# Differential-attention scores from turned key weights instead of from computed keys

## What was changed

The "KD" blocks are gone. Per head d the stream carries two units "KT" with the turned key weights of that head: the same bytes. TensorE multiplies them, in plain fp32 straight from `raw`, with the core's own queries: 8 matmuls a half, weights 128 x 128 and 64 moving columns each. The product (128 queries-and-sides by 2048) is split into `qk_hi` and `qk_lo` by ScalarE and VectorE, and 48 fp32r matmuls of 512 columns with `h_hi`/`h_lo` give the scores of a head, right after its last unit. A KT unit is not split, and its buffer comes free when TensorE is through with it. One more gate block ("G", 1) moves ahead of the end of the key stage; differential logits, exp and scaling of a head move to a few halves behind its scores; nsa steps are 5/2 halves apart instead of 8/3 and begin 5 halves behind the key stage instead of 11.

```diff
-GATES_EARLY = 1
+GATES_EARLY = 2
-STREAM = ([("C", 0, 3)] + mixed_stream([("C", 0, 1), ("K", 0, 4), ("V", 0, 4), ("KD", 0, 4), ("KD", 1, 4)], _own)
+STREAM = ([("C", 0, 3)]
+          + mixed_stream([("C", 0, 1), ("K", 0, 4), ("V", 0, 4)],
+                         [("Q", 2, 4), ("W1", 0, 4), ("Q", 3, 4), ("W1", 1, 4)])
+          + mixed_stream([("KT", d, 2) for d in range(DH)], [("Q", 0, 4), ("Q", 1, 4)] + [("G", n, 4) for n in range(GATES_EARLY)])
...
-    def diff_at(d):
-        return KV_END + 3 + 2 * d
     def nsa_at(u):
-        return KV_END + 11 + 8 * u // 3
+        return KV_END + 5 + 5 * u // 2
...
+        elif kind == "KT":
+            for part, half in enumerate(KT_HALVES[n]):
+                put(act, half + 3, "qk_hi", (n, part))
+                put(dve, half + 3, "qk_lo", (n, part))
+            put(pe, e, "d_scores", n)
+            last = n == DH - 1
+            put(dve, e + (3 if last else 4), "d_z", n)
+            put(dve, e + (3 if last else 5), "d_logits", n)
+            put(act, e + (4 if last else 6), "d_exp", n)
+            put(dve, e + (4 if last else 7), "d_scale", n)
...
     for d in range(DH):
-        h = diff_at(d)
-        put(pe, h, "d_scores", d)
-        put(dve, h + 3, "d_scores", d)
-        put(act, h + 4, "d_exp", d)
-        put(dve, h + 4, "d_scale", d)
-        put(pe, h + 5, "d_fold", d)
-        put(act, h + 8, "a_hi", d)
-        put(dve, h + 8, "a_lo", d)
+        h = KV_END + (6 if d == DH - 1 else 1 + d)
+        put(pe, h, "d_fold", d)
+        put(act, h + 3, "a_hi", d)
+        put(dve, h + 3, "a_lo", d)
...
+            def slot_read(u):
+                if HALF_OF[2 * u][0][0] == "KT":
+                    sp.wait_ge(half_done, 2 * u + 2)
+                else:
+                    sp.wait_ge(lo_ready, SPLIT_NO[2 * u + 1] + 1)
...
+            def keys_of_heads(b, u, part):
+                d = b[1]
+                if d == 0:
+                    if part == 0:
+                        pe.wait_ge(turn_used, TAKEN_NO["Q", 3] + 1)
+                    pe.wait_ge(acc_free[part], len(KV))
+                else:
+                    pe.wait_ge(qk_lo_ready, NT * (d - 1) + part + 1)
+                c0 = part % 2 * HALF
+                for a in range(4):
+                    for side in range(2):
+                        c = c0 + (2 * a + side) * P
+                        t = mm(acc[part][:, a * P + side * OWN:a * P + (side + 1) * OWN], raw[u % RAW][:, c:c + P],
+                               q_t[:, NH + 2 * d + side, :], start=True, stop=True)
+                return t
...
             def d_scores_step(d):
-                for side in range(2):
-                    t = mm(acc[d % 2][side * OWN:(side + 1) * OWN, :], q_t[:, NH + 2 * d + side, :], kd_t[:, 2 * d + side, :],
-                           start=True, stop=True)
+                for kt in range(KT):
+                    if kt % 4 == 0:
+                        pe.wait_ge(qk_lo_ready, NT * d + kt // 4 + 1)
+                    for step, (q, h) in enumerate(((qk_lo, h_hi), (qk_hi, h_lo), (qk_hi, h_hi))):
+                        t = mm(misc[:, :], q[:, kt, :], h[:, kt, :], start=kt == 0 and step == 0, stop=kt == KT - 1 and step == 2)
                 t.then_inc(d_scores_done, 1)
...
+            def qk_lo_step(arg):
+                d, part = arg
+                v.wait_ge(qk_hi_ready, NT * d + part + 1)
+                V.tensor_tensor(qk_lo[:, tiles4(part), :], acc[part][:, :].rearrange("p (k n) -> p k n", k=4),
+                                qk_hi[:, tiles4(part), :].bitcast(F32), ALU.subtract).then_inc(qk_lo_ready, 1)
+            def d_z_step(d):
+                v.wait_ge(d_scores_done, d + 1)
+                V.tensor_tensor(zd[d][:, :], misc[:, :], roots[:, :], ALU.mult).then_inc(d_raw_ready, 1)
```

More of the change, by code:

```diff
@@ L71, in mixed_stream @@
     return pieces
-GATES_EARLY = 1
+GATES_EARLY = 2
 GATES_RAW = 5
-_own = [("Q", 2, 4), ("W1", 0, 4), ("Q", 3, 4), ("W1", 1, 4), ("Q", 0, 4), ("Q", 1, 4)] + [("G", n, 4) for n in range(GATES_EARLY)]
-STREAM = ([("C", 0, 3)] + mixed_stream([("C", 0, 1), ("K", 0, 4), ("V", 0, 4), ("KD", 0, 4), ("KD", 1, 4)], _own)
+STREAM = ([("C", 0, 3)]
+          + mixed_stream([("C", 0, 1), ("K", 0, 4), ("V", 0, 4)],
+                         [("Q", 2, 4), ("W1", 0, 4), ("Q", 3, 4), ("W1", 1, 4)])
+          + mixed_stream([("KT", d, 2) for d in range(DH)], [("Q", 0, 4), ("Q", 1, 4)] + [("G", n, 4) for n in range(GATES_EARLY)])
           + [("G", n, 4) for n in range(GATES_EARLY, GATES_RAW)]
@@ L90 @@
 HALVES = len(HALF_OF)
+KT_HALVES = [[h for h, (b, _part) in enumerate(HALF_OF) if b == ("KT", d)] for d in range(DH)]
 UNITS = HALVES // 2
-TURNED = ("C", "K", "KD")
+SPLIT = [half for half, (b, _part) in enumerate(HALF_OF) if b[0] != "KT"]
+SPLIT_NO = {half: n for n, half in enumerate(SPLIT)}
+TURNED = ("C", "K")
 KV = [b for b in BLOCKS if b[0] in TURNED + ("V",)]
-OWNED = [b for b in BLOCKS if b[0] not in TURNED + ("V", "PX")]
+OWNED = [b for b in BLOCKS if b[0] not in TURNED + ("V", "PX", "KT")]
 KV_NO = {b: n for n, b in enumerate(KV)}
@@ L100 @@
 TILES = 2 * PAIRS
-KV_END = LAST["KD", 1]
+KV_END = LAST["KT", DH - 1]
 TILES_OF = {"UN": NH, "UD": 2 * DH, "FO": FT}
@@ L173, in schedule @@
     for d in range(DH):
-        h = diff_at(d)
-        put(pe, h, "d_scores", d)
-        put(dve, h + 3, "d_scores", d)
-        put(act, h + 4, "d_exp", d)
-        put(dve, h + 4, "d_scale", d)
-        put(pe, h + 5, "d_fold", d)
-        put(act, h + 8, "a_hi", d)
-        put(dve, h + 8, "a_lo", d)
-    assert h + 8 < FIRST["PX", 0]
+        h = KV_END + (6 if d == DH - 1 else 1 + d)
+        put(pe, h, "d_fold", d)
+        put(act, h + 3, "a_hi", d)
+        put(dve, h + 3, "a_lo", d)
+    assert h + 3 < FIRST["PX", 0]
     for u in range(TILES):
@@ L283, in build @@
         v_n = at("v_n", [P, NT, 2 * NG * HD], R_KV + 8 * KB)
-        kd_t = at("kd_t", [P, 2 * DH, S], R_KV + 32 * KB)
+        qk_hi = at("qk_hi", [P, KT, P], R_KV + 32 * KB, F32R)
+        qk_lo = at("qk_lo", [P, KT, P], R_KV + 40 * KB, F32R)
         y_hl = at("y_hl", [P, KT, DH, P], R_KV + 16 * KB, F32R)
@@ L310, in build @@
         cbias = at("cbias", [NC_, NH, OWN], MISC + 13 * KB)
-        top = [MISC + 15 * KB]
+        zd = [at(f"zd{d}", [P, S], MISC + (15, 17, 9, 11)[d] * KB) for d in range(DH)]
+        top = [MISC + 19 * KB]
         def small(name, shape, dt=F32):
@@ L379, in build @@
         d_bias_landed, gain_landed = sem("d_bias_landed"), sem("gain_landed")
-        d_scores_done, d_z_ready, d_p_exp, d_p_scaled = sem("d_scores_done"), sem("d_z_ready"), sem("d_p_exp"), sem("d_p_scaled")
+        qk_hi_ready, qk_lo_ready, d_scores_done = sem("qk_hi_ready"), sem("qk_lo_ready"), sem("d_scores_done")
+        d_raw_ready, d_z_ready, d_p_exp, d_p_scaled = sem("d_raw_ready"), sem("d_z_ready"), sem("d_p_exp"), sem("d_p_scaled")
         a_done, a_hi_ready, a_lo_ready = sem("a_done"), sem("a_hi_ready"), sem("a_lo_ready")
@@ L417, in _ @@
         def _(sp):
+            def slot_read(u):
[3 more added lines that the diff above has]
+                    sp.wait_ge(lo_ready, SPLIT_NO[2 * u + 1] + 1)
             def unit(u):
                 if u >= RAW:
-                    sp.wait_ge(lo_ready, 2 * (u - RAW + 1))
+                    slot_read(u - RAW)
                 sp.dma_start(raw[u % RAW][:, :], stream[u]).then_inc(w_landed[u % RAW], 16)
@@ L476, in _ @@
                                bass.AP(bias_d.tensor, side * w, [[1, OWN], [2 * w, PAIRS], [1, S]])).then_inc(bias_landed, 16)
-            pool.wait_ge(half_done, KV_END + 1)
+            pool.wait_ge(d_scores_done, DH)
             pool.dma_start(gain_row[:, :], bass.AP(mix_gain.tensor, 0, [[0, P], [1, DM]])).then_inc(gain_landed, 16)
@@ L655, in d_scores_step @@
                 if d == 0:
[L656 to L660, removed]
-                for side in range(2):
-                    t = mm(acc[d % 2][side * OWN:(side + 1) * OWN, :], q_t[:, NH + 2 * d + side, :], kd_t[:, 2 * d + side, :],
-                           start=True, stop=True)
+                    pe.wait_ge(kvc_ready, 2)
+                else:
+                    pe.wait_ge(d_raw_ready, d)
+                for kt in range(KT):
[3 more added lines that the diff above has]
+                        t = mm(misc[:, :], q[:, kt, :], h[:, kt, :], start=kt == 0 and step == 0, stop=kt == KT - 1 and step == 2)
                 t.then_inc(d_scores_done, 1)
@@ L669, in d_fold_step @@
                     pe.wait_ge(fold_ready, 1)
+                    pe.wait_ge(qk_lo_ready, NT * DH)
                 pe.wait_ge(d_p_scaled, d + 1)
-                if d > 0:
-                    pe.wait_ge(a_lo_ready, d)
+                if d >= 2:
+                    pe.wait_ge(a_lo_ready, d - 1)
                 for kt in range(NT):
-                    t = mm(acc[2][:, kt * OWN:(kt + 1) * OWN], p[d % 2][:, kt * P:(kt + 1) * P], fold[:, :], start=True, stop=True)
```

(84 more changed lines are left out.)

## The computation

```python
h = rms_norm(x, norm_mix_g[l])                 # x: 512 x 2048
proj = h @ w_in[l]
(..., q_d, k_d, v_d, g_m) = jnp.split(proj, SPLIT_POINTS, axis=-1)
q_d = q_d.reshape(B, S, DIFF_HEADS, 2, HD)     # 4 heads, 2 sides, 128 wide
k_d = k_d.reshape(B, S, DIFF_HEADS, 2, HD)
# per head, q1,k1 and q2,k2 being the two sides
a1 = masked_softmax(q1b @ k1.T * scale + bias, mask)
a2 = masked_softmax(q2b @ k2.T * scale + bias, mask)
a = a1 - lam * a2
```

## Baseline

| | |
|---|---|
| median of 3 runs | 972.59 us |
| profiled execution, its time | 970.35 us |
| span of its slowest core | 968.5 us |
| spans of all cores | 960.1 to 968.5 us |
| PE, DVE, ACT busy | 87%, 72%, 64% |
| DMA | 279.45 MB, 289 GB/s mean |
| TensorE granted clock, mean by core | 0.974 to 0.984 |

### One profiled run, no edit

How to read it: one execution, slowest core, us unless ns; L and a number is a source line. 1 busy time by engine, 2 the same in 40 slices (tenths; PEclk the granted TensorE clock), 3 DMA queues, 4 the chain that set the end, 5 groups by cost and what they waited for, 6 DMA issues and landing times.

```text
span 968.5 us, 10000 instructions; the slowest of 8 cores (960.1 to 968.5 us)
## 1 busy us (share of the span) xinstructions
PE 844.5 (87%) x3792; PEld 626.0 (65%) x3792; DVE 699.8 (72%) x772; ACT 617.1 (64%) x751; POOL 7.7 (1%) x17
## 2 busy tenths in 40 slices
PE   7999999999999999998878788877788787777875
PEld 6688888888887778776755465555455555444543
DVE  3665574444547987888888887887787778877775
ACT  3665453433445876877767776777777677666764
POOL 1000000010000000000000000000000000000000
PEclk8999999999999999999899989999999999999998
DMA  8985647579458868999999999999999999999994
GB/s 258 334 271 196 212 169 227 186 180 319 172 186 273 282 240 277 312 323 337 299 331 334 338 303 334 335 343 338 339 338 344 328 339 342 336 328 341 338 318 141
DMA packets 39855, 279.45 MB, mean 289 GB/s; under 512 B 4659, under 2 KB 4659, under 8 KB 7168
## 3 DMA queue, kind: packets, MB, share of 16 engines
q1 hardware_dynamic: 38592, 273.76, 85.1%
q0 software_dynamic: 1216, 5.06, 2.1%
HBM read 278.22 MB, written 0.58 MB: 288 GB/s over the span
## 4 chain that ended last, share of the span: by engine, by line
PE 40%; DMA 37%; DVE 13%; ACT 7%; issue 2%; SPq 1%; DVEq 0%; ACTq 0%
DMA raw<-in_stream 37%; PE acc L499 22%; DVE w_lo L1012 11%; PE ob L550 9%; ACT w_hi L800 6%; PE acc L529 2%; PE ob L511 2%; PE tw L634 1%; PE acc L732 1%; PE acc L700 1%; DVE fu L1255 0%; PE acc L662 0%; DVE sums L1243 0%; PE misc L597 0%; DVE y_hl L1142 0%
## 5 line engine op out<-in xcount | busy, mean ns | idle before, releaser
L1012 DVE TENSOR_TENSOR w_lo<-raw,w_hi 128x1024 fp32r<-128x1024 f32 x504 | 601.0, 1221 | 205.9 <-ACT w_hi L800 204.5
L800 ACT ACTIVATE w_hi<-raw 128x1024 fp32r<-128x1024 f32 x504 | 512.7, 1052 | 255.0 <-DMA raw<-in_stream 141.7
L550 PE MATMUL ob<-w_lo,h_hl 128*128 128x512 f32 x352 | 156.5, 445 | 55.7 <-DVE w_lo L1012 52.1
L550 PEld LDWEIGHTS ob<-w_lo,h_hl 128*128 128x128 f32 x352 | 67.3, 191 | 119.6 <-DVE w_lo L1012 110.2
L550 PE MATMUL ob<-w_hi,h_hl 128*128 128x512 f32 x352 | 141.0, 401 | 0.0
L499 PE MATMUL acc<-h_hi,w_lo 128*128 128x512 f32 x256 | 101.8, 398 | 7.3 <-DVE h_lo L1019 5.9
L550 PE MATMUL ob<-w_lo,f_hl 128*128 128x512 f32 x176 | 79.0, 449 | 30.4 <-DVE w_lo L1012 30.3
L499 PE MATMUL acc<-h_lo,w_hi 128*128 128x512 f32 x256 | 100.2, 391 | 0.0
L499 PE MATMUL acc<-h_hi,w_hi 128*128 128x512 f32 x256 | 100.2, 391 | 0.0
L550 PE MATMUL ob<-w_lo,own_hl 128*128 128x512 f32 x192 | 80.4, 419 | 0.1
L550 PEld LDWEIGHTS ob<-w_lo,f_hl 128*128 128x128 f32 x176 | 33.5, 190 | 66.6 <-DVE w_lo L1012 62.3
(11 more groups left out here) (200 smaller groups left out, 809.6 us busy)
## 6 DMA issues: line engine op xcount, KB each, us to landing
raw<-in_stream SPq DMA_DIRECT2D x248, 1024.0 KB, 8.4
raw<-in_stream SPq DMA_DIRECT2D x8, 512.0 KB, 9.9
x_nat<-in_x_rows SPq DMA_DIRECT2D x2, 2048.0 KB, 37.8
x_t<-in_x_turned SPq DMA_DIRECT2D x3, 1024.0 KB, 20.8
bias<-bias_d POOLq DMA_DIRECT2D x4, 512.0 KB, 23.1
own_nat<-in_own_rows POOLq DMA_DIRECT2D x1, 1024.0 KB, 11.6
gain_row<-in_mix_gain POOLq DMA_DIRECT2D x1, 1024.0 KB, 6.8
x_t<-in_x_turned SPq DMA_DIRECT2D x2, 256.0 KB, 9.3
```

The costliest lines, as they stand in the source:

```text
L550: t = mm(ob[OWN_NO[b] % 2][:, :], left_kt, w[i][:, a * COLS:(a + 1) * COLS], start=kt == 0 and step == 0, stop=kt == TILES_OF.get(b[0], KT ...
L800: A(w_hi[half % HL][:, :], raw[u % RAW][:, c:c + HALF], ACT.Copy).then_inc(hi_ready, 1)
L1012: V.tensor_tensor(w_lo[half % HL][:, :], raw[half // 2 % RAW][:, c:c + HALF], w_hi[half % HL][:, :].bitcast(F32), ALU.subtract).then_inc(l ...
```

## A guess before measuring

TensorE was taken to bound the kernel until the last key block, near 303 us, and the stream to bound later stages. Gains of 12 + 13 + 4 - 5, about 24 us, gave 948 us, range 938 to 964 us.

## On the chip

Faster: a run takes 1.2% less time than it did.

The changed kernel took 962.55 us (median) against 973.55 us of the kernel before on the same chip: ratio 0.9884, 95% interval 0.9841 to 0.9928, so 11 us less, or 1.2% by the ratio. The medians, here and for the other kernels, are over all executions, while the ratios leave out those in a slower state of the chip (here one of each kernel, at 1006.91 and 1008.50 us; the medians of the others are 961.11 and 972.59 us). On another chip the same pair gave 957.67 and 968.47 us, ratio 0.9880 (0.9859 to 0.9902). The forecast was 948 us with a range of 938 to 964 us: a gain of about 24 us, of which less than half came.

What follows compares the result with a forecast made beforehand.

Steps and rivals of the forecast that it cites:

- The net is 20 us less of TensorE's time: Key blocks and scores: 87 and 4 us of TensorE's matmuls go, 44 and 27 us are added.
- The feared doubling of the small matmuls: Turned key weights: small fp32 matmuls loading fresh weights from the ring cost 0.4 us instead of 0.2, adding some 26 us.
- The key stage should end at about 291 us: Key stage, bound by TensorE: 20 us less work, 8 us more for the gate block moved ahead, from near 303 us.
- 27 us of TensorE with 20 us of stream per head: Key stage: a head with its own units takes more TensorE time than its 6.6 units of stream at 339 GB/s.
- for waits in the new stage: Key stage: 5 us of gain taken off for splitting and transfers behind 11 us score bursts and KT buffers held longer.
- The stream is four units shorter behind it, 13 us: Behind the key stage: four units fewer to stream save 13 us; later stages, bound by the stream, shift with it.
- Most of the differential softmax leaves the stretch in which VectorE is full, worth 4 us: Stretch with VectorE full (300 to 350 us): about 2 us of VectorE a head leaves, worth some 4 us more.
- The slower rival: Small matmuls cost 0.4 us and transfers stop during four bursts, not caught up: 26 and 12 us more, 986 us; slower 0.07.

## Looking back

### Why the prediction was right in direction and too large

The main cause of the measured 11 us: up to about 306 us TensorE sets the pace, and the new score arithmetic takes about 20 us of its work out. With one more product left out of the scores (64 matmuls, 14.6 us) the kernel ended 11.8 us earlier than a near twin (the changed kernel with one small VectorE copy moved) on the same chip, so work taken from TensorE there comes out at the end. Of the 20 us some 12 were lost again on the way: 5.8 us ahead of the turned weights, 4.6 us in the first score burst (the 48 score matmuls of the first head and the wait in front of them), and 1.3 us in short waits among the turned weights. That leaves the 8 us by which the median core of the traced executions is ahead. The medians of the runs differ by 3 us more, which the two traces don't explain. "Half" is half a unit of the weight stream, "KT" the turned key weights.

**"The net is 20 us less of TensorE's time": held.** The old KD halves took 5.45 us each, 16 of them 87.2 us, and the four old score steps 1.0 us each. The new KT halves take 1.7 us each, 27.2 us in all, and a burst of 48 score matmuls 11.1 us, four of them 44.4 us. That is 91.2 less 71.6, or 19.6 us. (The forecast wrote 27 us for 128 small matmuls at 0.2 us, which makes 26; 27 is what they took.) The feared doubling of the small matmuls did not come, and the transfers, which stood still for up to 14 us while the ring was full, were caught up.

**"The key stage should end at about 291 us": the step that failed.** The forecast had the stage end 12 us earlier although a gate block had moved into it. In the median core its end went from 301.1 us to 306.5 us, 5.4 us later: 17.4 us short.

- 4.0 us are a double count. The old score steps did not run in the key stage but behind it: the stage ended at 301.2 us in the slowest core of before, and they started at 304.90, 307.95, 311.00 and 314.95 us. Their time was taken off the key stage, and for three of the four again as part of the 13 us behind it.
- 4.6 us are the first score burst, 15.7 us instead of 11.1 us. TensorE stood still for the copy of the compressed values (2.8 us in the median core), whose place in VectorE's order was behind two halves that the stream had not yet brought, and worked at 1.2 GHz for a few us after it (the rest). The forecast had compared 27 us of TensorE with 20 us of stream per head. That fits the three later heads, but the first head has only four units ahead of its burst: 10.6 us of TensorE (four KT halves, four own halves) against 12.4 us of stream at the late rate of 339 GB/s, and in the slowest core the DMA share was 1.01 there. With the copy and the order of the early units put right together the changed kernel went from 957.67 to 950.55 us; the burst itself gave 3.7 us of that in the traces.
- 5.8 us were lost ahead of the first KT unit. One key unit less and one own unit more should have brought it 9 us forward; it came 3.1 us forward. In all eight cores TensorE waited 2.7 us for `w_lo` there (0.97 us at half 18, 0.56 and 1.13 us at halves 34 and 35), and next to nothing in before. Both places lie at the end of four own halves in a row, which meet VectorE's other work that stands at fixed halves. The kernel before has four own halves in a row too, but not at these places, and with its order put back these waits were gone in all cores. The time at the low clock was 5.1 us, against 2.6 us in before (means of the cores), which costs about 1.3 us; on another chip, with 3.0 us at the low clock, the changed kernel took 128.5 us for the stretch instead of 130.6. Most of the other 1.8 us comes with counting by the median start of eight cores: core by core the stretch became 4.7 us shorter (mean), by the medians 3.4 us, and 0.3 us were missing at its start.
- 1.3 us are TensorE's waits for `w_lo` within the stage, at three places and the same in all cores.
- 1.7 us are left. 1.0 us of them is the turning of the first gate block, which now falls in this stage (small turning matmuls: 2.0 us before, 3.0 us after); the rest stays open.

The 5 us that the forecast took off "for waits in the new stage" were close to the 5.9 us that the first burst and these waits cost, though they were meant for transfers and splitting behind every burst, and three of the four bursts had no such wait. So 12.4 us of the error lie in this step. With 0.3 and 3.3 us of the next two terms, 24 us become the 8.0 us of the traces.

**"The stream is four units shorter behind it, 13 us": the size was right by luck, the reason wrong.** The gate block took 12.7 us behind the key stage and takes 8.5 us in it. It took 12.7 us not at the stream's pace (four units at 339 GB/s are 12.4 us), but because TensorE also did three old score steps and a folding there, 3.8 us. With the block put back behind the key stage the ratio was still 0.9844, against 0.9884 and 0.9880 for the changed kernel on other chips. In the traces the part from the first burst to the first unit of x took 134.4 us at a mean granted clock of 0.98 with the block put back, and 132.4 us at full clock in the changed kernel; at full clock the first would be about 132 us (an estimate, 134.4 times 0.98). The move was worth nothing that could be measured.

**"Most of the differential softmax leaves the stretch in which VectorE is full, worth 4 us": missed, 0.7 us.** VectorE's load did fall. The 24 halves from the third gate block to the first unit of x (halves 104 to 128) took 48.8 us before and 48.1 us after. These windows of that stretch, of before and then of the changed kernel, show why (columns: us, then busy of PE, PEld, DVE, ACT, POOL, granted clock, DMA share, GB/s):

```profile
314.00:363.00 49.00, 48.68 (x261) 37.13 (x261) 44.64 (x92) 40.12 (x74) 0.00 (x0) 1.00 0.78 261
```

```profile
312.00:362.00 50.00, 49.27 (x264) 38.75 (x263) 41.28 (x84) 36.93 (x69) 0.56 (x1) 1.00 0.70 239
```

TensorE is busy for all but 0.3 us of 49 before and all but 0.7 us of 50 after. The row that the forecast read for this (300 to 350 us: VectorE 47.26 us, TensorE 49.68 us) said the same, and it was taken for a VectorE row. Busy TensorE is not TensorE at its peak, but the traces show hardly any idle time in front of it that a lighter VectorE could close. That TensorE's own work paces this stretch was read, not tested by an experiment.

**The chances and the rival.** Faster was the likely side, and it came. The slower rival, small matmuls at 0.4 us and transfers lost behind the bursts, failed on both conditions.

### What to carry to other kernels

When steps sit at fixed places of an in-order engine, a new consumer has to be checked against the place of every producer it waits for: a 0.4 us copy placed behind two loads that the stream had still to bring stopped TensorE for 1.5 to 5.7 us, and in most cores its granted clock fell to 0.5 with it. Compare the stream with TensorE for every head and not for the mean one, as the first of them can have fewer units ahead of its burst. Price a change stage by stage with the same stage borders in both sums, so that a step that leaves one stage isn't taken off twice. And before giving time back for a lighter engine, read all engines of the window: where TensorE is busy 49.68 of 50 us, VectorE at 47.26 us is not what sets the pace.

### What the runs showed of the hardware

A small fp32 matmul with 128 x 128 weights and 64 moving columns held TensorE 0.21 us even in a row of eight fed with fresh weights from the stream's ring (1.7 us a half), the price of the same shape before.

The ring stood full and the stream still for stretches of the KT stage. These are rates of slices of 2.75 us from 190 to 300 us, changed kernel, slowest core:

```profile
GB/s 250 282 249 200 210 203 316 383 316 343 349 220 215 6 0 0 0 0 343 414 405 387 360 357 33 0 51 337 128 402 429 372 411 316 217 18 0 39 375 372
```

From the fourteenth value on the rate is near zero for 14 us, and then up to 429 GB/s, above the 338 GB/s of the late stages; TensorE had its data when it came to them. In the same stretch the queue that issues the stream waited for TensorE to be through with a KT unit, 17.1 us at the longest (us in total, times, longest):

```profile
SPq L438 <- PE acc L545: 63.1, 7, 17.1
```

The three chips differed more than the change was worth: the kernel before took 973.55, 986.85 and 968.47 us. On the second, cores had many stretches, most of them of 5 to 20 us, with a granted clock of 0.81 in the TensorE-bound stages, beside the 0.5 that the others showed too; its mean from 190 to 300 us was 0.92 in one core:

```profile
190.00:300.00 110.00, 109.21 (x589) 94.67 (x587) 55.39 (x66) 48.77 (x65) 2.47 (x4) 0.92 0.71 232
```

The Trainium skill, "TensorE: Matmul & The Clock Gate", section "Seeing it yourself", knows such a level, 13/16 or 0.8125 of full speed, from a peak-current limiter; the records of this chip have exactly 0.8125, and those of the four executions traced on the other two chips have only 0.5 and full speed. That section has the level held while the load lasts. Here it came in stretches with full speed between them, and on two of three chips the traced executions show none, though TensorE was as full there; for these executions the measurement decides.
